# Halo keys turned on TensorE, scaled states on GpSimd, gate rows and row tiles moved in a hybrid attention and linear-attention layer

**Trace summary.** One profiled execution on the slowest core, in us unless ns is written; L12 is line 12 of the kernel. 1 busy time (PEld: TensorE's weight loads), 2 busy tenths in 40 slices (PEclk: granted clock), 3 DMA queues, 4 the chain that ended last, 5 costly groups with the idle time before them and its releaser, 6 DMA issues.

```text
span 1210.6 us, 22217 instructions; the slowest of 8 cores (1190.6 to 1210.6 us)
## 1 busy us (share of the span) xinstructions
PE 1091.4 (90%) x6287; PEld 547.5 (45%) x6412; DVE 679.3 (56%) x1319; ACT 587.9 (49%) x1371; POOL 79.4 (7%) x121
## 2 busy tenths in 40 slices
PE   3676997788879999999999999979999999999997
PEld 1332443344445666645454454434444444444443
DVE  4887246666755656656656666624333333347765
ACT  3766457767745555656665556533321111123422
POOL 1000001000000000000000000110002211000011
PEclk9888999999989999999999999989999999999999
DMA  9999247611146323255424677691035854009633
GB/s 200 202 173 197 66 79 131 89 48 35 38 70 89 70 53 55 45 82 85 84 54 80 126 131 121 110 154 32 13 93 69 95 81 66 1 19 223 160 122 122
DMA packets 213718, 113.89 MB, mean 94 GB/s; under 512 B 177504, under 2 KB 201312, under 8 KB 213600
## 3 DMA queue, kind: packets, MB, share of 16 engines
q1 hardware_dynamic: 157056, 69.97, 28.9%
q0 software_dynamic: 56544, 42.51, 23.0%
HBM read 91.30 MB, written 16.84 MB: 89 GB/s over the span
## 4 chain that ended last, share of the span: by engine, by line
PE 67%; DVE 10%; ACT 9%; issue 7%; DMA 5%; ACTq 1%; DVEq 1%; SPq 1%; POOL 0%; POOLq 0%
PE bank L544 20%; PE bank L906 9%; PE bank L866 7%; PE bank L901 5%; PE bank L923 5%; PE bank L942 5%; DMA kqT<-kqn 3%; PE bank L721 2%; PE bank L899 2%; PE bank L568 2%; PE bank L562 2%; ACT ubb L1125 2%; PE bank L694 1%; DVE ubb L1502 1%; DVE ef L1450 1%
## 5 line engine op out<-in xcount | busy, mean ns | idle before, releaser
L544 PE MATMUL bank<-wbuf,hTo 128*128 128x512 bf16 x1119 | 261.9, 380 | 3.5 <-issue 0.9
L544 PEld LDWEIGHTS bank<-wbuf,hTo 128*128 128x128 bf16 x1152 | 129.0, 119 | 99.6 <-issue 2.0
L1031 ACT ACTIVATE PT<-bank 128x512 bf16<-128x512 f32 x192 | 104.3, 597 | 41.1 <-PE bank L570 40.7
L906 PE MATMUL bank<-hTo,wfc 128*128 128x512 bf16 x497 | 118.0, 379 | 0.8
L1197 ACT ACTIVATE sg<-bank 128x512 f32<-128x512 f32 x64 | 38.2, 597 | 152.0 <-PE bank L906 152.0
L1298 DVE TENSOR_REDUCE ssq<-sqs 128x8 f32<-128x512 f32 x117 | 79.7, 682 | 30.2 <-ACT sqs L1020 27.7
L866 PE MATMUL bank<-hTo,wbuf 128*128 128x512 bf16 x374 | 84.4, 384 | 1.0 <-issue 0.6
L544 PE MATMUL bank<-wbuf,hTh 128*128 128x512 bf16 x331 | 80.8, 387 | 1.1 <-issue 0.7
L1311 DVE TENSOR_TENSOR tr<-bank,rs 128x128 f32<-128x128 f32 x117 | 34.1, 292 | 83.0 <-ACT rs L980 82.7
L978 ACT ACTIVATE rs<-ssq 128x8 f32<-128x8 f32 x117 | 24.5, 209 | 109.5 <-DVE ssq L1298 109.3
L906 PEld LDWEIGHTS bank<-hTo,wfc 128*128 128x128 bf16 x512 | 50.1, 98 | 60.4
(11 more groups left out here) (204 smaller groups left out, 1917.4 us busy)
## 6 DMA issues: line engine op xcount, KB each, us to landing
wbuf<-w_in POOLq DMA_DIRECT2D x26, 512.0 KB, 6.9
xt<-xs SPq DMA_DIRECT2D x18, 512.0 KB, 5.3
xr<-xs SPq DMA_DIRECT2D x16, 512.0 KB, 5.0
out<-of POOLq DMA_DIRECT2D x16, 512.0 KB, 2.9
scr<-ost SPq DMA_DIRECT2D x32, 130.0 KB, 1.9
nat<-scr SPq DMA_DIRECT2D x32, 130.0 KB, 3.8
ubst<-xs SPq DMA_DIRECT2D x8, 512.0 KB, 4.7
scru<-ubb POOLq DMA_DIRECT2D x16, 256.0 KB, 2.4
```

The costliest lines, as they stand in the source:

```text
L544: mm = pe.matmul(m.banks[tile % 4], lhsT=m.hsrc(b.L0, 128, b.d, c), rhs=W[:, c, :], start=(c == 0), stop=(c == 7))
L906: mm = pe.matmul(B[2 * p + 1], lhsT=wt[:, goff + c, :], rhs=m.hTo[:, c, tok], start=(c == 0), stop=(c == 7))
L1031: act.activation(out=m.PT[e % 4], in_=m.banks[4 + which], func=AF.Exp, scale=0.125).then_inc(s["ex"], 1)
```

**Timings so far.**

| | before |
|---|---|
| median of 3 runs | 1208.62 us (1207.82 to 1212.62) |
| profiled execution, span | 1210.6 us (slowest core; the cores span 1190.6 to 1210.6) |
| mean granted TensorE clock of the two dies | 0.978, 0.974 |
| PE busy | 1091.4 us, 90% |
| DVE busy | 679.3 us, 56% |
| ACT busy | 587.9 us, 49% |
| POOL busy | 79.4 us, 7% |

**Task.**

```python
h = _rmsnorm(x, norm_g)
proj = h @ w_in                       # qg, kg, vg and the low-rank gate glr are columns of it
lg = log_sigmoid(glr @ w_g2 + b_g) / 16        # per head and key column

def _gla_chunk_step(state, inp):      # scan along the tokens
    q, k, v, lg = inp
    cum = jnp.cumsum(lg, axis=2)
    o_inter = einsum('bhid,bhde->bhie', q * exp(cum), state)
    att = ...                         # causal, inside the chunk, with the same decays
    o_intra = einsum('bhij,bhje->bhie', att, v)
    last = cum[:, :, -1:, :]
    new_state = exp(last)[..., None] * state + einsum('bhjd,bhje->bhde', k * exp(last - cum), v)
    return new_state, o_intra + o_inter
o = _head_rmsnorm(o, g_norm)
```

**Patch.**

- Units 0 to 15: the scaled keys are turned by four PE transposes into a PSUM bank and copied out by VectorE, in place of a DMA transpose. Both stand one unit behind.
- The own x tiles 20 to 31 come two steps later; one pair of steps has no tile.
- Small constants and masks are loaded behind unit 15. The key weights come in two loads, of 128 and 384 columns, in place of four of 128.
- The scaled copies Sb of the state are made on GpSimd in place of ScalarE. GpSimd's output store of step j stands in step j + 1.
- The gate rows of the own blocks 5, 6 and 7 are computed at the end of the step (or stage) before the one that needs them, in bank 2.
- Four z products are started inside the attention in place of three.

```diff
-X_STEPS = [[0, 1, 2, 3], [4, 5], [6, 7]] + [[t] for t in range(8, 32)] + [[] for _ in range(12)]
+X_STEPS = [[0, 1, 2, 3], [4, 5], [6, 7]] + [[t] for t in range(8, 20)] + [[], []] + [[t] for t in range(20, 32)] + [[] for _ in range(10)]
...
-        dst = m.kd4[u // 4][:, :, h * 128:(h + 1) * 128] if u < 16 else m.ktk4[(u // 4) % 2][:, :, h, :]
-        sp.dma_start_transpose(out=dst, in_=m.ktT[unit_tile(u)]).then_inc(s["kd_in%d" % h], 16)
+        sp.dma_start_transpose(out=m.ktk4[(u // 4) % 2][:, :, h, :], in_=m.ktT[unit_tile(u)]).then_inc(s["kd_in%d" % h], 16)
...
-    for dst, src in ((m.trif, m.trif_d), (m.gqb, m.gq_d), (m.gkb, m.gk_d), (m.gqk, m.gqk_d), (m.gnb, m.gn_d)):
-        sp.dma_start(out=dst, in_=src).then_inc(s["const_b"], 16)
-    sp.dma_start(out=m.cbf[:, 128:13 * 128], in_=m.cbf_d[:, 128:13 * 128]).then_inc(s["mask_in"], 16)
     for u in range(32):
-        key_rows(u)
+        if u == 16:
+            for dst, src in ((m.trif, m.trif_d), (m.gqb, m.gq_d), (m.gkb, m.gk_d), (m.gqk, m.gqk_d), (m.gnb, m.gn_d)):
+                sp.dma_start(out=dst, in_=src).then_inc(s["const_b"], 16)
+            sp.dma_start(out=m.cbf[:, 128:13 * 128], in_=m.cbf_d[:, 128:13 * 128]).then_inc(s["mask_in"], 16)
+        if u >= 16:
+            key_rows(u)
...
+    def k_transposes(u):
+        tv = m.bankb[(2, 5)[u % 2]][:, 0:512].rearrange("p (i t) -> p i t", t=128)
+        pe.wait_ge(s["ktT"], u + 1)
+        if u >= 2:
+            pe.wait_ge(s["ktk"], u - 1)
+        src = m.ktT[unit_tile(u)]
+        for i in range(4):
+            t = pe.transpose(out=tv[:, i, :], in_=src[:, i * 128:(i + 1) * 128], identity=m.ident)
+        t.then_inc(s["kt_ps"], 1)
...
     def halo_rows(c):
         if c == 0:
-            for h in range(4):
-                pe.wait_ge(s["kd_in%d" % h], 64)
+            pe.wait_ge(s["ktk"], 16)
...
+        if u >= 1:
+            k_transposes(u - 1)
         for t in X_STEPS[1 + u]:
             if t < 16:
                 x_transposes(t)
...
+    gate_rows(5, m.banks[2])
     for j in range(16):
         u = 20 + j
-        if j < 12 and j % 4 == 0:
-            gate_rows(5 + j // 4, m.banks[1])
...
         outputs(j)
         if j < 12:
             q_proj(u)
+        if j < 8 and j % 4 == 3:
+            gate_rows(6 + j // 4, m.banks[2])
...
-            act.activation(out=m.Sb[j % 2][:, h * 256:(h + 1) * 256], in_=m.U[:, h, :], func=AF.Copy,
-                           scale=m.dec[:, h, j:j + 1]).then_inc(s["Sb"], 1)
...
+    def key_rows(u):
+        h = u % 4
+        tv = m.bankb[(2, 5)[u % 2]][:, 0:512].rearrange("p (i t) -> p i t", t=128)
+        v.wait_ge(s["kt_ps"], u + 1)
+        v.tensor_copy(out=m.kd4[u // 4][:, :, h * 128:(h + 1) * 128], in_=tv).then_inc(s["ktk"], 1)
...
-    for h in range(4):
-        pool.dma_start(out=m.Wkg[:, :, h * 128:(h + 1) * 128], in_=columns(m, 0, 8, C_KG + h * 128, 128)).then_inc(
-            s["wk_in%d" % h], 16)
+    pool.dma_start(out=m.Wkg[:, :, 0:128], in_=columns(m, 0, 8, C_KG, 128)).then_inc(s["wk_in0"], 16)
+    pool.dma_start(out=m.Wkg[:, :, 128:512], in_=columns(m, 0, 8, C_KG + 128, 384)).then_inc(s["wk_in1"], 16)
...
+    def states(j):
+        for h in range(4):
+            pool.wait_ge(s["U"], 4 * j + h + 1)
+            pool.wait_ge(s["dec"], 4 * (j // 4) + h + 1)
+            if j >= 1:
+                pool.wait_ge(s["o_ps"], 2 * (j - 1) + h // 2 + 1)
+            pool.tensor_scalar(out=m.Sb[j % 2][:, h * 256:(h + 1) * 256], in0=m.U[:, h, :], scalar1=m.dec[:, h, j:j + 1],
+                               scalar2=None, op0=ALU.mult).then_inc(s["Sb"], 1)
+
     for j in range(16):
...
-        pool.wait_ge(s["ubb"], 4 * j + 4)
-        pool.dma_start(out=m.scru[j * 128:(j + 1) * 128, :], in_=m.ubb[j % 2]).then_inc(s["u_st%d" % (j % 2)], 16)
+        if j >= 1:
+            out_store(j - 1)
+        if j < 15:
+            states(j)
```

More of the change, by code:

```diff
@@ L289, in xn_of @@
             return self.xg[X_ORDER[t]]
-        return self.xn[t % 2] if t < 26 else self.xg[12 + t % 4]
+        return self.xn[t % 2] if t < 24 else self.xg[12 + t % 4]
     def hT_of(self, t):
@@ L344 @@
 SIGNALS = (
-    "cbf_in", "mask_in", "ngb_in", "w2_in", "const_b", "pos_in", "x_in0", "x_in1", "x_in2", "x_in3", "wgl_in", "wk_in0", "wk_in1", "wk_in2", "wk_in3", "wq_in", "wv_in", "w1_in", "w2_in0", "w2_in1", "w2_in2",
+    "cbf_in", "mask_in", "ngb_in", "w2_in", "const_b", "pos_in", "x_in0", "x_in1", "x_in2", "x_in3", "wgl_in", "wk_in0", "wk_in1", "wq_in", "wv_in", "w1_in", "w2_in0", "w2_in1", "w2_in2",
     "x_sq", "x_ln", "x_rs", "xn", "x_tr", "hT", "hT_in0", "hT_in1",
@@ L356 @@
     "u_st0", "u_st1", "u_in0", "u_in1", "u_in2", "u_in3", "g_zero", "w2part", "negb", "wglr", "glr_ps", "glr", "glrd", "glrb", "glrc", "lgt_ps", "ef",
-    "sp", "cum", "nr", "ek", "eq", "dec", "k_ps", "q_ps", "ktT", "qtT", "kd_in0", "kd_in1", "kd_in2", "kd_in3", "gt_ps", "gt", "s_ps", "u0", "sb0",
+    "sp", "cum", "nr", "ek", "eq", "dec", "k_ps", "q_ps", "ktT", "qtT", "kt_ps", "ktk", "kd_in0", "kd_in1", "kd_in2", "kd_in3", "gt_ps", "gt", "s_ps", "u0", "sb0",
     "U", "Sb", "v_ps", "vg", "att_ps", "am", "kv_ps", "o_ps", "osq", "oln", "ors", "ubb",
@@ L395, in key_rows @@
         sp.wait_ge(s["ktT"], u + 1)
-        if u >= 4:
-            sp.wait_ge(s["kd_in%d" % h], 16 * (u // 4))
+        if u >= 20:
+            sp.wait_ge(s["kd_in%d" % h], 16 * ((u - 16) // 4))
         if u == 20:
@@ L634, in pe_attention @@
                 pe.wait_ge(s["q_free"], 48)
-            z_product(nc, m, s, i - NB)
+            for k in ((0,), (1, 2), (3,))[i - NB]:
+                z_product(nc, m, s, k)
 def unit_tokens(m, u):
@@ L662, in gate_rows @@
     def gate_rows(g, bank):
-        if g >= 5:
-            pe.wait_ge(s["ktT"], 4 * g)
+        if g == 5:
+            pe.wait_ge(s["hT"], 16)
+        elif g >= 6:
+            pe.wait_ge(s["glrd"], g)
         hT_wait(pe, s, min(4 * g + 4, 32))
@@ L687, in k_proj @@
             pe.wait_ge(s["ktT"], u - 1)
-        if u >= 20 and u % 4 == 0:
-            pe.wait_ge(s["glrd"], u // 4 + 1)
-        if u < 4:
+        if u < 2:
             pe.wait_ge(s["wk_in%d" % u], 16)
@@ L765, in state_sum @@
             for h in range(4):
-                pe.wait_ge(s["kd_in%d" % h], 16 * (n + 5))
+                pe.wait_ge(s["kd_in%d" % h], 16 * (n + 1))
         for hp in range(2):
@@ L819, in pe_gla @@
             k_proj(u)
+            k_transposes(15)
             q_proj(u)
@@ L874, in pe_z @@
     pe.wait_ge(s["uab"], 32)
-    for k in range(3, 48):
+    for k in range(4, 48):
         z_product(nc, m, s, k)
@@ L1038, in stats @@
         act.wait_ge(s["x_in%d" % x_slot(t)], 16 * X_USES[t])
-        if 18 <= t < 26:
+        if 18 <= t < 24:
             act.wait_ge(s["hT_in%d" % (t % 2)], 16 * ((t - 16) // 2))
-        if t >= 30:
+        if t >= 28:
             act.wait_ge(s["hT_in%d" % (t % 2)], 16 * ((t - 18) // 2))
@@ L1105, in values @@
                 s["vg"], 1)
-    def states(j):
-        for h in range(4):
[L1109 to L1112, removed]
-            act.activation(out=m.Sb[j % 2][:, h * 256:(h + 1) * 256], in_=m.U[:, h, :], func=AF.Copy,
-                           scale=m.dec[:, h, j:j + 1]).then_inc(s["Sb"], 1)
     def norms(j):
@@ L1167, in act_gla @@
             decays(u)
-        if j < 15:
-            states(j)
         for t in X_STEPS[22 + j]:
@@ L1455, in keys @@
         v.wait_ge(s["ek"], u + 1)
-        if u >= 8:
-            v.wait_ge(s["kd_in%d" % (u % 4)], 16 * ((u - 8) // 4 + 1))
+        if 8 <= u < 24:
+            v.wait_ge(s["kt_ps"], u - 7)
+        if u >= 24:
+            v.wait_ge(s["kd_in%d" % (u % 4)], 16 * ((u - 24) // 4 + 1))
         if u >= 24:
@@ L1468, in queries @@
         if u == 20:
-            v.wait_ge(s["hT_in0"], 80)
-            v.wait_ge(s["hT_in1"], 80)
+            v.wait_ge(s["hT_in0"], 64)
+            v.wait_ge(s["hT_in1"], 64)
         v.scalar_tensor_tensor(out=m.qtT[unit_tile(u)], in0=bank.rearrange("p (i t) -> p i t", t=128), scalar=128.0 ** -0.5,
@@ L1528, in dve_gla @@
             gate_parts(u // 4 + 1, m.banks[4])
+        if u >= 1:
+            key_rows(u - 1)
         for t in X_STEPS[1 + u]:
@@ L1539, in dve_gla @@
             keys(u)
+            key_rows(15)
         if x >= 1:
@@ L1551, in dve_gla @@
         u = 20 + j
-        if j < 12 and j % 4 == 0:
-            gate_parts(5 + j // 4, m.banks[1])
         if j >= 1:
@@ L1556, in dve_gla @@
         band(j)
+        if j < 12 and j % 4 == 0:
+            gate_parts(5 + j // 4, m.banks[2])
         if j < 12:
@@ L1680, in pool_gla, with out_store @@
         pool.dma_start(out=m.Wvg[:, c:c + 4, col:col + 512], in_=columns(m, c, c + 4, C_VG + col, 512)).then_inc(s["wv_in"], 16)
+    def out_store(j):
+        pool.wait_ge(s["ubb"], 4 * j + 4)
+        pool.dma_start(out=m.scru[j * 128:(j + 1) * 128, :], in_=m.ubb[j % 2]).then_inc(s["u_st%d" % (j % 2)], 16)
+    def states(j):
[6 more added lines that the diff above has]
```

(8 more changed lines are left out.)

**After the run.** The edit saved 0.95% of the run time.

The changed kernel takes 1198.08 us (median of 4 runs, 1197.12 to 1199.47), where the kernel before takes 1208.62 us. All times and ratios here leave out the runs in which the cores of one die showed a lower granted clock than the others and took longer. The ratio is 0.9905, 95% interval 0.9876 to 0.9934: 11.5 us faster by the ratio, where 22 us had been forecast.

A forecast was written before the change was run, and what follows sets the result against it. The prediction took a loop of ScalarE, VectorE and PE to hold the own steps and full DMA the halo units; 18 us and 4 us make 22 us, giving 1186.5 us, range 1173 to 1201.

The forecast's parts named there:

- The loop through ScalarE: Own steps: PE waits 15.5 us for the mask behind ScalarE's state copies; moving them and the gate rows returns about 18 us.
- The gate rows a step ahead: PE's 12.1 us of waits for gate rows, counted among the waits from which about 18 us come back.
- The halo units: Stage with DMA full (share 1.14); key transposes leave the DMA queues for PE and VectorE, net gain about 4 us.
- the last DMA wait: Halo units: the 3.8 us wait for the last turned keys goes.
- freer queues: The own tiles' transposes, with the DMA queue to themselves, should give some 5 us.
- VectorE copies: Halo units: sixteen added copies of half the width of one taking 688 ns, about 5.5 us.
- PE's own 9 us as the floor: Own steps: a step takes about 10.5 us, of which PE works about 9, and that limits the gain.
- The rival by way of GpSimd: Own steps: copies over 2.5 us on GpSimd, or holding up VectorE, give 12 us steps, 1230 us; slower overall given 0.04.

**Why the prediction was right in its direction and wrong in its size.**

The main cause of the outcome: the scaled state copies on GpSimd, put alone into the kernel before, make it 16.2 us faster (ratio 0.9866, 0.9824 to 0.9909), and the new place of the gate rows takes about 9.5 us of that back (with it undone the kernel goes from ratio 0.9905 to 0.9826). What is left of the change, halo keys, tiles, constants, key weights and z products together, comes by difference to about 5 us: 16.2 + 4.8 - 9.5 = 11.5. That rest without the halo keys, added to the copies, measured 0.9816 (0.9768 to 0.9865), 6 us better than the copies by themselves. The intervals overlap in both cases, so these 5 to 6 us are not clear of noise.

**The loop through ScalarE: right.** The prediction said that the own steps were held by a ring in which ScalarE squares the outputs behind its state copies and PE waits for the mask, and that taking the copies off ScalarE would give about 18 us before PE limits the step. With the copies alone, own steps 0 to 12, counted from PE's scores in one to those in the other, took 121.4 us where they had taken 137.9, 16.5 us less, and 16.2 us reached the end. Put back on ScalarE inside the changed kernel, the copies cost 18 us. VectorE's waits for ScalarE's norm factors between 180 and 310 us fell from 24.1 us to 12.8 in the changed kernel, and PE's for the mask from 15.5 to 7.0 in the first 345 us. So the loop was right and its size near; the 18 us had the gate rows in them, though, and the copies gave almost all of it by themselves.

**The gate rows a step ahead: the step that failed.** The prediction counted PE's 12.1 us of waits for gate rows among what would come back, and said that the gate rows were in its sum. They cost time instead. Only 5.9 of the 12.1 us stood in the own steps, which the move touches; the rest lay in the halo units. For the own blocks, the end of one step's list and the head of the next are the same place, so in the order of PE and ScalarE the change moved nothing. What it moved was VectorE's splitting of the rows: it had stood ahead of the norm and the mask, and now stood behind the mask, which waits for the values and scores of the same step. From 160 us on PE's waits for the gate rows went from 5.9 us in two waits to 10.4 us in three, 3.10, 3.99 and 3.27 us long. With the splitting put ahead of the mask alone they were 4.9 us and the kernel took 1192.32 us; with the old order, and bank and waits of before, they were 1.6 us and it took 1188.35 us: 8.8 us of waits less, of the 9.5 us. The diff had shown this order; the prediction followed the name of the move and not the place of the VectorE call.

**The waits cost, not the clock behind them.** In the changed kernel eight projection matmuls behind such a wait took 3.19 us, most of it at a granted clock of 1.2 GHz, and 1.89 us at 2.4 GHz. That looks like a second cost, but core 4 tells it apart: it has the same three waits and no low clock between 165 and 300 us, and its own steps 0 to 12, by their masks, take 130.4 us, where the seven cores with two or three low stretches take 131.3 to 132.4. With the old order all eight cores take 122.3 us. In the kernel before, cores with one to three low stretches there take 139.6 to 139.8 us alike. So the estimate, from one core without low stretches, is some 8 us for the waits and 1 to 2 us for the clock.

**The halo units: a gain of 4 us that did not come.** The prediction took 3.8 us for the last DMA wait and some 5 us for freer queues, less 5.5 us of VectorE copies. The halo products began at 117.6 us against 117.7, and the same units began them at 119.5 us in another kernel that leaves them as before, so the gain was between nothing and 2 us. The terms were there but of other sizes. The copies took 424 ns each and not half of 688, so 6.8 us of an engine that had been busy 15.8 of 20 us before and now was 17.3, and the last one still made PE wait 1.9 us. With the keys turned by DMA again and the tiles and constants as changed, the halo products began 5.0 us earlier, at 112.6 us, and no DMA wait over 0.6 us stood right ahead of them. So moved tiles, constants and key weights had removed that wait without it (which of them is not separated), and turning the keys on PE and VectorE spent what they gave. This stands out of the 2 us by which the mark moves: the two kernels with the keys by DMA and the moved loads began at 112.6 and 113.0 us, the four with the keys on PE at 117.1 to 117.6. Timed, this is not settled: the ratio of the changed kernel with the keys by DMA, 0.9919 (0.9879 to 0.9960), cannot be told from the change's 0.9905, and with the old gate rows the step between keys on PE and keys by DMA is 0.9826 to 0.9816.

**PE's own 9 us as the floor: near, but another ring holds the step.** The forecast had a step fall from 10.5 us towards 9, with PE's own work as the limit. Plain late steps take 9.7 us, by the chain of waits of the changed kernel (its plain step 10, core 2; start, duration, what):

```profile
286.88 3.63 PE bank L755 x16
...
290.70 0.28 ACT vg L1119
...
291.19 0.70 ACT ef L1085
...
291.97 0.64 ACT ef L1087
...
292.70 1.24 DVE ef L1455
...
294.08 0.64 ACT ek L1099
...
295.95 0.49 DVE U L1507
...
296.57 3.61 PE bank L755 x16
```

The new ring goes from PE's values over ScalarE's gate, VectorE's running sum, ScalarE's exponential and the state update back to PE; no GpSimd work is in it, and PE is idle in it for at most 0.9 us at a time.

**The rival by way of GpSimd: its price was far off.** It wanted over 2.5 us a copy. A copy took 1053 ns, so four take 4.2 us of a step of 10, and of the eight cores of the changed kernel one (core 3) shows a PE wait for such a copy, 2.9 us, once, in the last steps. It is not what holds the steps.

**What was not in the sum.** Behind step 12 the change gives time back. From the mask of step 12 to the attention's first exponential 48.8 us became 53.2 (medians of each core's own difference), but 1.7 us of this is the mark, as that mask now comes 0.6 us behind the step's scores and not 2.3. From the scores of step 12 the way took 51.1 us and now 53.8, 2.7 us more. None of that is in steps 12 to 15, which take 25.1 us from scores to scores in both; it stands behind the scores of step 15, where PE waits for the attention's turned keys and queries, which come by DMA, 4.7 us now and 2.8 before (medians of the cores). It is not the price of the copies: with them alone this last part was 25.1 us, with 25.9 before and 28.5 in the whole change. VectorE's tables for the attention's angles make PE wait 3.5 us for two masks there, but they do so with the copies alone as well. Which of the other parts lengthens the wait stays open.

**What to carry to other kernels.**

Work is moved ahead only if every engine's part of it moves: follow the whole path (here PE, ScalarE, VectorE, PE) and compare the place of each call in each engine's list, as the end of one loop step is the head of the next. A copy off the ring may take twice as long on an idle engine and still pay. Before DMA work is moved to the compute engines because the queues look full, ask which wait ends last and whether a smaller move ends it: here the DMA wait of 3.8 us ahead of the halo products went with the moved loads, and turning the keys on the compute engines gave the 5 us back. And when a stage is timed between two marks, see whether the change moves the mark.

**What the runs showed of the hardware.**

A scaled copy of 128x256 f32 to bf16 takes 913 to 925 ns on GpSimd in steps without a row tile and 496 ns on ScalarE. Four in a row take 3.63 us in steps without a row tile and 4.36 us in steps with one. GpSimd's timeline in the changed kernel, a step with a tile and one without:

```profile
188.16 4.36 POOL L1706 TENSOR_SCALAR late<-U,dec 128x256 bf16<-128x256 f32 x4 [2.97 <-DVE U L1507]
...
276.96 3.63 POOL L1706 TENSOR_SCALAR late<-U,dec 128x256 bf16<-128x256 f32 x4 [4.86 <-DVE U L1507]
```

The 0.73 us is one copy of the four, which takes up to 1643 ns in steps 1 to 6, beside VectorE's normalising of a tile; the normalising itself keeps its 1272 to 1276 ns:

```profile
L1706 POOL TENSOR_SCALAR late<-U,dec x24: 913/922/1643, 188.2 to 246.3; 128x256 bf16<-128x256 f32 x24
...
L1706 POOL TENSOR_SCALAR late<-U,dec x20: 913/915/925, 252.8 to 299.1; 128x256 bf16<-128x256 f32 x20
```

The columns are the least, median and longest duration in ns, and the first and last start in us. In steps 12 to 14, beside VectorE's angle tables, single copies take up to 2022 ns. The Trainium skill, "SBUF — State Buffer", section "SBUF: two separate sides", states that VectorE and GpSimd share a port pair which one instruction holds to its end, and that a VectorE instruction with two SBUF inputs takes it against a GpSimd one that reads SBUF. The trace agrees: the normalising reads the tile and the gains from SBUF, and the one GpSimd copy that starts beside it, 0.42 us behind its start, takes 730 ns longer.

The granted clock fell to 1.2 GHz behind 19 of the 24 waits of 3.1 to 4.0 us that PE spent on the gate rows (three on each of eight cores), and not behind the other five. With the gate rows put back to their old place, where the longest such wait in these steps is 1.6 us, it fell behind none. And low stretches cost little in this ring: cores with two or three of them took 1 to 2 us longer over steps 0 to 12 than the one core with none. That PE's idle time in each step takes up the slower matmuls would explain it; it is not shown.
